# Seven products of quarters for fourteen more pieces of an input projection

## The diff under test

Fourteen more pieces are computed as seven products of quarters: ao, av, cq, ck, cv, bq and bv in two halves each. The conv pieces, the input gates and B's keys (bk) stay as they were. For the fourteen, VectorE forms all four sums of weights (`w_sums_d`) and the sum of the shared pair, ScalarE copies the three shared products to SBUF, and VectorE assembles; the results go to `out_gate`, `vals` or, for norm pieces, `unscaled`, from where Square, Sigmoid and the scaling by the gain now read. The shared products go to `value_ps` up to piece 12 and to `sum_ps` after it. VectorE assembles a piece between a unit's maxima and the work behind its exponents, also for the gates. The sums of the activations (`h_sums`) are formed in slot 2 in place of slot 9. In piece order the waits for a free bank stand behind the shared products, and `head_sums` ahead of the last product. `vals` and `out_gate` are laid out by column halves. Weight blocks go round three places from the start; two expert loads wait for the second branch block in place of the first.

```diff
@@ names and places
-        quarters = [mem[:, 4096:4096 + 3 * 512]... for mem in (early, expert0)]
+        quarters = [mem[:, at:at + 3 * 512]...
+                    for mem, at in ((expert0, 4096), (gates, 3072), (early, 4096), (expert0, 4096))]
+        unscaled = [mid[:, 3072 + 512 * n:3584 + 512 * n] for n in range(2)]
-        home = [n % 2 for n in range(first_gates)] + [2, 0, 1, 2, 0, 1] + [2, 1, 0, 1]
+        home = [n % 3 for n in range(n_in + 4)]
+        early_quartered = [piece_of(name, half) for name in ("ao", "av", "cq", "ck", "cv", "bq", "bv") for half in range(2)]
+        quartered = early_quartered + gate_pieces
+        def shared_bank(i):
+            return value_ps if i <= U0 else sum_ps
@@ sync
-                        sp.wait_ge(piece_done, last_piece[n_in] + 1)
+                        sp.wait_ge(piece_done, last_piece[n_in + 1] + 1)
@@ scalar, ahead of the factor of a norm piece
+                    if i - 1 in quartered and i - 1 in norm_pieces:
...
+                        act.wait_ge(z_ready, quartered.index(i - 1) + 1)
+                        act.activation(sq[j % 2], unscaled[j % 2], ACT.Square).then_inc(sq_ready, 1)
+                    if i - 1 in quartered and PIECES[i - 1][1] == "ao":
+                        act.wait_ge(z_ready, quartered.index(i - 1) + 1)
+                        act.activation(result_of(i - 1), result_of(i - 1), ACT.Sigmoid).then_inc(bank_free[(i - 1) % 2], 1)
+                    if i in quartered:
...
+                        act.copy(shared_of(i)[:, 0:3 * P], shared_bank(i)[:, 0:3 * P]).then_inc(shared_read, 1)
@@ vector, weight_sums(i) for a piece that is no gate
+                    b = piece_block[i]
+                    dve.wait_ge(block_in[home[b]], 16 * turn_of(b))
+                    if q >= 2:
+                        dve.wait_ge(piece_done, quartered[q - 2] + 1)
+                    dve.tensor_tensor(s1, quarter(i, 1, 0), quarter(i, 1, 1), ALU.add).then_inc(w_sums_d, 1)
+                    dve.wait_ge(w_sums_d, 4 * q + 1)
+                    dve.tensor_tensor(quarter(i, 1, 0), quarter(i, 0, 0), quarter(i, 1, 0), ALU.subtract).then_inc(w_sums_d, 1)
+                    dve.tensor_tensor(s2, s1, quarter(i, 0, 0), ALU.subtract).then_inc(w_sums_d, 1)
+                    dve.wait_ge(w_sums_d, 4 * q + 3)
+                    dve.tensor_tensor(s4, quarter(i, 0, 1), s2, ALU.subtract).then_inc(w_sums_d, 1)
@@ vector, sum_products(i)
                     dve.tensor_tensor(both, ps[:, 3 * P:4 * P], got[:, 0:P], ALU.add).then_inc(z_step, 1)
...
+                    first = dve.tensor_tensor(z[:, 0:3 * P], ps[:, 0:3 * P], got[:, 0:3 * P], ALU.add)
...
+                        dve.tensor_tensor(got[:, 3 * P:4 * P], got[:, P:2 * P], got[:, 2 * P:3 * P], ALU.add).then_inc(z_step, 1)
...
+                    dve.tensor_tensor(z[:, 3 * P:4 * P], got[:, 3 * P:4 * P], both, ALU.add).then_inc(z_step, 1)
...
+                    dve.tensor_tensor(middle, middle, both.unsqueeze(1).to_broadcast([P, 2, P]), ALU.add).then_inc(z_ready, 1)
+                    if kind == "norm":
...
+                        dve.tensor_scalar(ug[j % 2], z, par[:, gain[name]:gain[name] + 1], None, ALU.mult).then_inc(bank_free[i % 2], 1)
@@ vector, loop over the slots
                             dve.tensor_tensor(mm[z], nm[z][:, 0:2], cum[:, h:8:4], ALU.subtract).then_inc(mx_ready, 1)
+                        if i - 1 in quartered:
+                            sum_products(i - 1)
...
-                    if i - 1 in gate_pieces:
-                        sum_products(i - 1)
-                    if i + 1 in gate_pieces:
-                        weight_sums(i + 1)
-                    if i == IG + 3:
...
+                    if i - 1 in quartered and not U0 <= i < U0 + NU:
+                        sum_products(i - 1)
+                    if i != IG and (i + 2 if i == IG - 1 else i + 1) in quartered:
+                        weight_sums(i + 2 if i == IG - 1 else i + 1)
+                    if i == 2:
...
@@ tensor, one piece
-                        if i >= 2 and i != IG:
+                        if i >= 2 and i != IG and i not in quartered:
                             pe.wait_ge(bank_free[i % 2], freed(i - 2))
...
+                            product(shared_ps[0], quarter(i, 0, 0), h[0][0])
+                            if i == IG + 1:
+                                fold_gates()
...
+                                pe.wait_ge(w_sums_d, 4 * q + 2)
+                            product(shared_ps[1 + swap], s1, h_sums[:, 0])
+                            product(shared_ps[2 - swap], quarter(i, 1, 0), h_sums[:, 2]).then_inc(shared_done, 1)
+                            pe.wait_ge(bank_free[i % 2], freed(i - 2))
+                            product(ps[:, 0:P], quarter(i, 0, 1), h[1][0])
+                            if i == IG - 1:
+                                pe.wait_ge(bank_free[IG % 2], freed(IG - 2))
+                                input_gates()
+                            product(ps[:, P * (2 - swap):P * (3 - swap)], quarter(i, 1, 1), h_sums[:, 3])
...
+                                pe.wait_ge(w_sums_d, 4 * q + 4)
+                            product(ps[:, 3 * P:4 * P], s2, h_sums[:, 1])
+                            head_sums(i)
+                            ins = product(ps[:, P * (1 + swap):P * (2 + swap)], s4, h[1][1])
```

More of the change, by code:

```diff
@@ L194, in build_hybrid_layer @@
         QK = dict(cq=0, ck=4, bq=8, bk=12, aq=16, ak=20)
-        vals = early[:, 24 * SEQ:24 * SEQ + 3 * TT * WIDTH].rearrange("p (n t c) -> p n t c", n=3, t=TT)
+        vals = early[:, 24 * SEQ:24 * SEQ + 3 * TT * WIDTH].rearrange("p (n h t c) -> p n h t c", n=3, h=2, t=TT)
         VAL = dict(cv=0, bv=1, av=2)
@@ L198, in build_hybrid_layer @@
         slots_w = [stream[:, 0:4096], stream[:, 4096:8192], expert0[:, 0:4096]]
-        quarters = [mem[:, 4096:4096 + 3 * 512].rearrange("p (j k n) -> p j k n", j=3, n=P) for mem in (early, expert0)]
+        quarters = [mem[:, at:at + 3 * 512].rearrange("p (j k n) -> p j k n", j=3, n=P)
+                    for mem, at in ((expert0, 4096), (gates, 3072), (early, 4096), (expert0, 4096))]
+        unscaled = [mid[:, 3072 + 512 * n:3584 + 512 * n] for n in range(2)]
         h_sums = mid[:, 6144:8192].rearrange("p (j k n) -> p j k n", j=4, n=P)
-        out_gate = stream[:, 8192:8192 + TT * WIDTH].rearrange("p (t c) -> p t c", t=TT)
+        out_gate = stream[:, 8192:8192 + TT * WIDTH].rearrange("p (h t c) -> p h t c", h=2, t=TT)
         rel_raw = gates[:, 0:2048].rearrange("p (k h) -> p k h", h=B_HEADS)
@@ L414, in gate_of, with piece_of, quarters_of @@
             return gates[:, 2 * SEQ * g:2 * SEQ * (g + 1)]
+        def piece_of(name, half):
+            return next(i for i, p in enumerate(PIECES) if p[1] == name and p[2] == half)
+        early_quartered = [piece_of(name, half) for name in ("ao", "av", "cq", "ck", "cv", "bq", "bv") for half in range(2)]
+        quartered = early_quartered + gate_pieces
+        def quarters_of(i):
+            return quarters[quartered.index(i) % 2 + (2 if i in gate_pieces else 0)]
         def quarter(i, cols, ks):
@@ L419, in quarter, with shared_of, both_of, result_of @@
             return block_sb(piece_block[i], KD)[:, 4 * ks:4 * ks + 4, at:at + P]
[L421 to L430, removed]
+        def shared_of(i):
+            at = 512 * (quartered.index(i) % 2)
+            return work[:, at:at + 512] if i in gate_pieces else gates[:, 4608 + at:5120 + at]
+        def shared_bank(i):
+            return value_ps if i <= U0 else sum_ps
+        in_value_bank = sum(i <= U0 for i in early_quartered)
+        def both_of(i):
+            n = quartered.index(i) % 2
+            return rs_w[n][:, 0:P] if i in gate_pieces else gates[:, 5632 + P * n:5760 + P * n]
+        def result_of(i):
+            kind, name, n = PIECES[i]
+            if kind == "gate":
+                return gate_of(n)
+            if kind == "norm":
+                return unscaled[norm_pieces.index(i) % 2]
+            return (out_gate[:, n] if name == "ao" else vals[:, VAL[name], n]).rearrange("p t c -> p (t c)")
+        def value_of(name, t, at, width):
+            return vals[:, VAL[name], at // 256, t, at % 256:at % 256 + width]
         def unit_in_slot(i, lag):
@@ L967, in _ @@
                         act.activation(e3[:, :, 4:8], e3[:, :, 4:8], ACT.Ln, bias=1.0).then_inc(ig_a_step, 1)
-                    if i < NP:
+                    if i < NP and i not in quartered:
                         kind, name, n = PIECES[i]
                         ps = piece_ps[i % 2]
-                        if kind != "gate":
-                            act.wait_ge(piece_done, i + 1)
+                        act.wait_ge(piece_done, i + 1)
                         if kind == "norm":
@@ L978, in _ @@
                             act.activation(sq[j % 2], ps[:, :], ACT.Square).then_inc(sq_ready, 1)
-                        elif kind == "value" and name != "ao":
```

(88 more changed lines are left out.)

74 lines of the change are left out of this document (42 added, 32 removed).

## The program it belongs to

```python
h = rmsnorm(x, norm_g)                                   # 256 x 1024
aq, ak, av, ao, ai, af, bq, bk, bv, cq, ck, cv, gates = jnp.split(h @ w_in, IN_SPLITS, axis=-1)
# aq ... cv: 512 columns each; ai, af: 4 each; gates: 3072
qk = jax.nn.silu(causal_conv(jnp.concatenate([aq, ak], axis=-1), conv_w, conv_b))
ha = rmsnorm(mlstm_chunkwise(...aq, ak, av...), a_norm_g) * jax.nn.sigmoid(ao)
bq, bk = rmsnorm(bq), rmsnorm(bk);  cq, ck = rmsnorm(cq), rmsnorm(ck)     # per head of 64
hb = chunk_band_attention(bq, bk, bv, rel);  hc = rmsnorm(diff_attention(cq, ck, cv, t5, lam))
g = jax.nn.sigmoid(gates)
y = g[0] * (ha @ w_br[0]) + g[1] * (hb @ w_br[1]) + g[2] * (hc @ w_br[2])
x = x + y @ w_o
x = x + hier_moe(rmsnorm(x, norm2_g))                    # 32 experts, top 1 group, top 2 experts
```

## Baseline

| what | value |
|---|---|
| median of 3 runs | 568.27 us |
| the profiled execution, its own time | 568.35 us |
| its span in the profile | 566.6 us |
| TensorE (PE) busy | 554.5 us, 98% |
| VectorE (DVE) busy | 186.3 us, 33% |
| ScalarE (ACT) busy | 123.7 us, 22% |
| GpSimd (POOL) busy | 78.1 us, 14% |
| chain that ended last | PE 91%, DMA 6%, DVE 1%, ACT 1% |

### Its profile

The page is one execution under the profiler, slowest core; times in us unless marked ns, Lnnn a source line. Parts: engine busy times, 40 slices in busy tenths (PEclk is TensorE's granted clock), DMA queues, the critical chain, the costliest instruction groups (busy, mean ns, idle before and its releaser), DMA issues.

```text
span 566.6 us, 9234 instructions
## 1 busy us (share of the span) xinstructions
PE 554.5 (98%) x3672; PEld 371.2 (66%) x3672; DVE 186.3 (33%) x594; ACT 123.7 (22%) x317; POOL 78.1 (14%) x78
## 2 busy tenths in 40 slices
PE   8999999999999999999999999999999999999995
PEld 4873488668857999999886567555555444444441
DVE  3440212234435566763111145331111121222112
ACT  3101212344654222422000125011111111111101
POOL 0012600100023444450032000000000000000000
PEclk9999999999999999999999999999999999999998
DMA  9954334440743333422999908899999999999982
GB/s 268 301 188 162 137 145 149 149 149 18 280 149 120 119 120 121 149 120 95 407 416 381 403 8 300 315 419 421 420 419 422 419 421 420 419 420 420 420 357 78
DMA packets 41466, 150.77 MB, mean 266 GB/s; under 512 B 6300, under 2 KB 8908, under 8 KB 29004
## 3 DMA queue, kind: packets, MB, share of 16 engines
q1 hardware_dynamic: 40640, 149.51, 67.9%
q10 hardware_dynamic: 780, 0.62, 0.4%
HBM read 149.07 MB, written 1.05 MB: 265 GB/s over the span
## 4 chain that ended last, share of the span: by engine, by line
PE 91%; DMA 6%; DVE 1%; ACT 1%; SPq 0%; issue 0%; DVEq 0%
PE piece L1724 15%; PE piece L1686 10%; PE piece L1692 8%; PE sum_ps L566 8%; PE score L566 7%; PE piece L1747 7%; PE sum_ps L1692 6%; PE piece L1805 5%; DMA gates<-in_w_e_up_dram 5%; PE score L619 4%; PE piece L637 4%; PE outT_ps L619 4%; PE score L1571 2%; PE sum_ps L520 1%; PE sum_ps L1652 1%; PE turn_ps L1588 1%
## 5 line engine op out<-in xcount | busy, mean ns | idle before, releaser
L1724 PE MATMUL piece<-mid,stream 128*128 128x256 f32 x384 | 85.7, 380 | 0.7 <-DVE mid L1073 0.5
L1724 PEld LDWEIGHTS piece<-mid,stream 128*128 128x128 f32 x384 | 72.2, 190 | 13.2 <-issue 3.6
L1686 PE MATMUL piece<-stream,mid 128*128 128x512 f32 x128 | 56.9, 594 | 0.7 <-ACT stream L982 0.7
L1686 PEld LDWEIGHTS piece<-stream,mid 128*128 128x128 f32 x128 | 23.8, 190 | 28.8 <-issue 27.2
L1747 PE MATMUL piece<-mid,stream 128*128 128x256 f32 x128 | 27.8, 379 | 0.0
L1747 PEld LDWEIGHTS piece<-mid,stream 128*128 128x128 f32 x128 | 24.3, 190 | 3.3
L637 PE MATMUL piece<-work 64*128 64x512 f32 x52 | 25.8, 615 | 0.3 <-ACT work L628 0.3
L555 DVE COPY work<-stream 128x256 f32 x56 | 12.7, 289 | 31.5 <-issue 31.4
L596 DVE COPY work<-score 128x256 f32<-128x256 f32 x8 | 3.4, 425 | 59.7 <-PE score L589 59.7
L793 POOL TENSOR_TENSOR early<-work,mid 128x512 f32<-128x512 f32 x8 | 10.2, 1275 | 92.1 <-ACT mid L958 92.1
L628 ACT COPY work<-score 128x512 f32<-128x512 f32 x16 | 9.4, 587 | 61.9 <-PE score L619 54.5
(11 more groups left out here) (361 smaller groups left out, 1079.4 us busy)
## 6 DMA issues: line engine op xcount, KB each, us to landing
stream<-in_w_in_dram SPq DMA_DIRECT2D x13, 2048.0 KB, 7.8
early<-in_w_e_gate_dram SPq DMA_DIRECT2D x11, 1024.0 KB, 20.1
early<-in_w_e_down_dram SPq DMA_DIRECT2D x11, 1024.0 KB, 27.3
mid<-in_w_e_gate_dram SPq DMA_DIRECT2D x9, 1024.0 KB, 14.5
stream<-in_w_e_down_dram SPq DMA_DIRECT2D x8, 1024.0 KB, 22.5
expert<-in_w_e_up_dram SPq DMA_DIRECT2D x7, 1024.0 KB, 20.5
early<-in_w_e_up_dram SPq DMA_DIRECT2D x7, 1024.0 KB, 26.4
gates<-in_w_e_up_dram SPq DMA_DIRECT2D x7, 1024.0 KB, 15.9
```

The costliest lines, as they stand in the source:

```text
L1686: ins = pe.matmul(ps[:, :], hT[:, k, P * n:P * n + P], w[:, k, :], start=(k == 0), stop=(k == KD - 1))
L1724: ins = pe.matmul(ps[:, SEQ * half:SEQ * half + SEQ], w[:, k, P * ch:P * ch + P], hT[:, k, :], start=(k == 0), stop=(k == KD - 1))
```

## A guess before measuring

TensorE was taken to bound the kernel from the first product to the experts; 568.3 - 8.9 (shorter pieces) + 2.2 (VectorE's added work) gave about 561.6 us, range 558.8 to 566.2 us.

## Measured

About level: a run takes 0.18% more time than it did.

The changed kernel takes 568.96 us (median of 12 runs, 568.33 to 570.52), the kernel before 568.22 us in 12 runs beside it: a ratio of 1.0018, 95% interval 1.001 to 1.0026. It is 0.2% slower, where 561.6 us was forecast. The profiled execution took 568.97 us.

What follows compares the result with a forecast made beforehand.

Steps and rivals of the forecast that it cites:

- no piece would wait for anything new: From first product to experts, shorter TensorE pieces shorten the kernel unless a piece then waits for something new.
- What a piece gains: On TensorE, eight value pieces change by 0.62 us each and six norm pieces by 0.66 us: 8.9 us off the path.
- That all of it arrives at the end: Later stages, the experts' weight stream included, are released by events that move with TensorE, so all 8.9 us should arrive.
- VectorE beside GpSimd's tables: From 45 to 75 us, weight sums beside GpSimd's bias tables delay the input gates TensorE waits for: 1 to 3 us.
- The margin beside the units of A: For pieces beside units of A, VectorE's added work leaves a small margin: charged under 1 us.
- The strongest way to a slower kernel: Every weight sum meets GpSimd: 9.7 us a piece against 6.25, some 17 us over five pieces, about 576 us.

## Afterwards

### Why the prediction was wrong

The changed kernel is 0.2% slower (568.96 against 568.22 us, ratio 1.0018), where 6.7 us less had been forecast. The main cause: the fourteen pieces became 8.9 us shorter on TensorE, and new waits of TensorE, with the lower clock that two of them brought on, cost 9.4 us. The largest wait, ahead of piece 9, comes from VectorE's sums of weights running beside GpSimd's bias tables; with the tables alone moved to a time when they meet little of VectorE's work, the kernel took 563.53 us, 5.7 us less.

The step that failed is that no piece would wait for anything new beyond VectorE's work. The prediction charged 2.2 us for that work, and put every other new wait, and the clock of TensorE, at nothing. In the traces these cost 3.1 us for the clock, 2.4 us for the wait for B's keys and 1.2 us for the wait in piece 17; the wait that was charged cost 2.6 us. Another 0.3 us were lost ahead of the first piece in quarters; that is no more than the 0.37 us by which the end of this stretch differs between kernels that are alike up to there, so no cause is given for it.

- What a piece gains. It was put at 0.62 us for a value piece and 0.66 us for a norm piece, from 6.87 and 6.91 us for full products against 6.25 us for a gate piece in quarters. This held: the new pieces take 2.68 + 3.57 us, and where nothing waits (from the first unit of A to the first of C) four pieces brought 2.53 us of 2.56.
- That all of it arrives at the end. The step that carries a gain from the projection to the end held: from the branch products on the two kernels keep their distance within 0.2 us (0.75 us there, 0.6 us at the end of the span), and with the waits taken away (tables moved, bv as full products, the head sums in piece 17 later) the kernel took 559.71 us, 8.5 us below the one before.
- VectorE beside GpSimd's tables. The prediction named this stretch and the mechanism, and charged 1 to 3 us for it. Counted between moments at which both kernels start the same work, it cost 4.1 us net. A gap of 3.83 us stands where the kernel before had two waits, of 0.69 and 0.26 us. Behind each of those two the first products took some 0.26 us more, at the full clock; behind the one gap that is paid once. That leaves 2.6 us for the gap, within what was charged. The other 1.5 us is the lower clock behind it, which was left out. Beside the tables six weight sums took 1.22 to 1.34 us in place of 0.69, GpSimd's tables took 12.86 us in place of 9.85, and VectorE was without a pause from 53.4 to 75 us. The Trainium skill, SBUF — State Buffer, section Who interferes with whom, says that an instruction of VectorE with two inputs in SBUF contends with one of GpSimd that reads SBUF, and that the ports they share are an exclusive lock. By that rule, the trace agrees as far as it goes: the six sums went back to 0.68 or 0.69 us when the tables were moved, and the last four sums and the last four tables ran beside each other at 1.26 and 1.20 us each, as if they took turns. In the assembly beside the tables the steps with two inputs in SBUF took 0.36, 0.82 and 1.08 us in place of 0.28, 0.29 and 0.42, while the steps that read one input from PSUM kept their 0.28 and 0.54 us.
- The margin beside the units of A, charged with up to 1 us. There was none to pay: VectorE is busy for 6.3 to 7.2 us of slots of 8.2 to 8.6 us.
- The wait for B's keys, which the prediction did not look for. It said that the pieces shorten the kernel unless one then waits for something new, and then looked at VectorE's work alone. The diff also moves the head sums (the sums over heads that TensorE forms for the norm piece of the slot before), in a quartered piece from the middle to ahead of the last product. The factor of a norm piece is made from them by two activations and a product on GpSimd, and the first unit of B waits for the last such piece. Before, GpSimd was done at 168.40 us and the scores began at 169.08; after, TensorE was free at 166.4 us and the keys were ready at 168.65. That is a wait of 2.39 us. With bv's two pieces as full products, which put the sums back to the middle, the wait was gone and the kernel took 566.64 us, 2.7 us less, although these two pieces then cost 1.24 us more.
- The same kind of term in piece 17, the first piece of B's keys, a full product with head sums in its middle: they now wait for a Square that stands behind the assembly of piece 16 on VectorE and the exponents on ScalarE. TensorE stood idle for 0.90 us, and its slot became 1.17 us longer. No kernel changed this alone; with the sums put later in the piece, beside the two other changes, the wait was gone.
- The clock. No term was set down for it. The granted clock was 1.00 until TensorE had stood idle for 3.83 us, and then 0.50 to 0.55 for some 3 us; behind the gap of 2.39 us it was 0.67 and 0.54 for some 4 us. The work behind the gaps became longer by 1.47 us (over the same products behind a short wait at a clock of 1.00) and by 1.67 us. With idle products in the two gaps and nothing else changed, the clock stayed at 1.00 and the kernel took 565.53 us, 3.7 us less (2.8 to 4.7 us). The Trainium skill, TensorE: Matmul & The Clock Gate, section Part 1: The HAM clock gate, says that the array runs at 1.2 GHz when it has been idle and at 2.4 GHz when busy. By that rule, the trace agrees: the two gaps are followed by the lower level, and filling them keeps the upper one.
- The strongest way to a slower kernel was put as every weight sum meeting GpSimd, with 576 us. Such meetings made the largest single wait, but beside the tables they are confined to the sums of pieces 8 and 9. The kernel became slower by three waits of 0.9 to 3.8 us and the clock behind two of them, and not by one large term.

The sum as it should have been, in the terms that the prediction used: 568.2 + 0.3 (ahead of the first piece in quarters) - 8.9 + 4.1 (tables, gap and clock, net of old waits) + 1.2 (piece 17) + 2.4 (B's keys) + 1.7 (clock behind them) = 569.0 us, against 568.96 measured. Its terms are differences between marks of the same two traces, so it adds up by itself; what caused the large ones rests on the kernels that changed one thing each.

### What to carry to other kernels

When a change makes the bottleneck engine's pieces shorter and moves work to an engine that was idle, list every semaphore on which the bottleneck engine waits in those pieces and follow each one back through the other engines' orders, also those whose producers the diff only moves; small slacks (here 0.7 us for B's keys) can turn into waits as soon as the pieces shrink. Look at what the second engine's neighbours do in the same time before its work is priced at the undisturbed duration. And price a gap of a few microseconds on TensorE at more than its length: behind those of 2.4 and 3.8 us the products ran at about half the clock, for 1.5 to 1.7 us more.

### What the runs showed of the hardware

- A gap of 2.4 us on TensorE was enough to bring the granted clock to about one half behind it. With the bias tables moved it did so although TensorE had stood idle for no more than 0.90 us at a time since 36 us. The shorter gap cost as much at the lower clock (1.67 us) as the longer one of 3.83 us (1.47 us), so in these two that cost does not go with the gap's length. Behind the gap of 0.90 us in the same run the granted clock was 1.00. The windows around the gap of 2.38 us in the kernel with the bias tables moved (columns as above):

```profile
162.00:164.00 2.00, 0.62 (x8) 0.55 (x8) 0.12 (x1) 0.00 (x0) 2.00 (x2) 1.00 0.00 0
164.00:166.00 2.00, 2.00 (x13) 1.76 (x10) 1.58 (x7) 0.00 (x0) 1.74 (x2) 0.62 0.00 0
```

- A short wait costs a little more than its length at the full clock too: with the tables moved, the 24 products behind a wait of 0.26 us took 2.95 us in place of 2.68, and in the kernel before, 4 products behind the wait of 0.69 us took 1.98 us, where 16 in a row take 6.87.
- Contention between VectorE and GpSimd costs both: VectorE's sums of 128 x 512 took 1.22 to 1.34 us beside the tables for 0.69, and GpSimd's twelve tables 12.86 us for 9.85. Steps of VectorE that read one input from PSUM were no longer beside the tables than without them.
